# Expert weights of a mixture of experts in three places instead of two, with turns in three chains and no second load for an expert's further block

**Profile.** The page is one execution under the profiler, slowest core; times in us unless marked ns, Lnnn a source line. Parts: engine busy times, 40 slices in busy tenths (PEclk is TensorE's granted clock), DMA queues, the critical chain, the costliest instruction groups (busy, mean ns, idle before and its releaser), DMA issues.

```text
span 2063.6 us, 29109 instructions
## 1 busy us (share of the span) xinstructions
PE 1638.8 (79%) x9798; PEld 967.5 (47%) x9798; DVE 916.8 (44%) x1783; ACT 321.2 (16%) x686; POOL 282.3 (14%) x394
## 2 busy tenths in 40 slices
PE   3998897938888787788579889795778887887874
PEld 1474455834444444444237444585444444444442
DVE  3856755252333333333377565724333333333434
ACT  2242335110000000000033323602000000000000
POOL 0013220001111111111000321200111111111110
PEclk9999999958999999999889989997799999999998
DMA  8941351426999999999787124252499999999993
GB/s 264 311 140 48 111 168 59 165 77 247 406 414 403 390 407 400 396 394 394 292 269 226 42 82 144 82 204 82 144 415 389 404 388 401 401 392 407 394 422 154
DMA packets 152846, 563.71 MB, mean 273 GB/s; under 512 B 16814, under 2 KB 109214, under 8 KB 117438
## 3 DMA queue, kind: packets, MB, share of 16 engines
q1 hardware_dynamic: 137680, 539.34, 67.9%
q0 software_dynamic: 11200, 16.82, 2.6%
q10 hardware_dynamic: 3888, 6.61, 1.0%
HBM read 557.99 MB, written 24.67 MB: 282 GB/s over the span
## 4 chain that ended last, share of the span: by engine, by line
PE 45%; DMA 33%; DVE 7%; SPq 7%; issue 6%; ACT 2%; DVEq 0%; POOLq 0%; POOL 0%; ACTq 0%
PE bank L540 41%; DMA ring<-w 30%; PE bank L834 2%; DMA pool_b<-b_ada 2%; SPq L429 1%; DVE acc L1226 1%; PE bank L856 1%; SPq L504 1%; SPq L506 1%; SPq L423 1%; SPq L417 1%; DVE ring L1405 1%; ACT pool_a L1113 1%; DMA pool_a<-y_rows 1%; SPq L412 1%
## 5 line engine op out<-in xcount | busy, mean ns | idle before, releaser
L540 PE MATMUL bank<-ring,pool_a 128*64 128x256 f32 (+2 forms) x5728 | 844.0, 456 | 237.5 <-DMA ring<-w 192.2
L540 PEld LDWEIGHTS bank<-ring,pool_a 128*64 128x64 f32 (+1 forms) x5728 | 428.8, 148 | 622.8 <-issue 251.7
L1655 DVE TENSOR_SCALAR pool_a<-pool_a 128x256 f32<-128x256 f32 x70 | 20.6, 294 | 709.6 <-ACT pool_a L1142 709.6
L540 PE MATMUL bank<-hT,ring 128*128 128x512 f32 (+1 forms) x672 | 306.4, 613 | 32.9 <-DVE pool_b L1390 29.3
L540 PEld LDWEIGHTS bank<-hT,ring 128*128 128x128 f32 (+1 forms) x672 | 127.6, 193 | 195.7 <-issue 159.7
L1142 ACT ACTIVATE pool_a<-bank 128x256 f32<-128x256 f32 x70 | 26.8, 383 | 1134.6 <-PE bank L540 1134.6
L540 PE MATMUL bank<-ring,hT 128*128 128x256 f32 x768 | 168.6, 380 | 1.9 <-ACT hT L1127 1.9
L540 PEld LDWEIGHTS bank<-ring,hT 128*128 128x128 f32 x768 | 145.0, 190 | 25.6 <-issue 6.4
L1771 POOL COPY tok_now<-slot_tok 64x1 int32 (+1 forms) x70 | 12.5, 179 | 871.2 <-PE bank L834 578.0
L1656 DVE RECIPROCAL pool_a<-pool_a 128x256 f32<-128x256 f32 x70 | 122.7, 1753 | 2.4
L1667 DVE TENSOR_TENSOR pool_a<-bank,g_bc 64x512 f32<-64x512 f32 x140 | 96.4, 689 | 27.1 <-PE bank L540 26.1
(11 more groups left out here) (260 smaller groups left out, 1342.1 us busy)
## 6 DMA issues: line engine op xcount, KB each, us to landing
ring<-w SPq DMA_DIRECT2D x207, 2048.0 KB, 13.9
ring<-w_ada SPq DMA_DIRECT2D x40, 1024.0 KB, 12.1
ring<-w_in SPq DMA_DIRECT2D x24, 1024.0 KB, 5.9
pool_b<-w_ada SPq DMA_DIRECT2D x16, 1024.0 KB
ring<-w_out SPq DMA_DIRECT2D x8, 1024.0 KB, 10.4
hT<-y_rows SPq DMA_DIRECT2D x4, 1024.0 KB, 5.8
pool_a<-y_rows SPq DMA_DIRECT2D x4, 1024.0 KB, 9.9
ring<-rpb_padded ACTq DMA_DIRECT2D x16, 132.5 KB, 7.5
```

The source lines that it names most:

```text
L540: return nc.tensor.matmul(out, lhsT, rhs, start=start, stop=stop, skip_group_check=True)
```

**Timings so far.**

| what | value |
|---|---|
| median of three runs | 2065.15 us |
| profiled execution, its own time | 2065.4 us |
| its span | 2063.6 us |
| granted TensorE clock, mean | 0.921 |
| PE busy | 1638.8 us (79%) |
| DVE busy | 916.8 us (44%) |
| ACT busy / POOL busy | 321.2 / 282.3 us |
| bytes moved by DMA | 563.71 MB |

**Computes.**

```python
scores = sigmoid(h @ router_w); sel = scores + router_b     # 32 experts in 4 groups of 8
best   = argmax(sum of the two largest sel of each group)
eidx   = top-2 experts inside that group                    # 2 experts for each of 512 tokens
gw     = scores[eidx] / sum(scores[eidx])
y      = (silu(x @ w1[e]) * (x @ w3[e])) @ w2[e]            # w1, w3: 1024 x 512, w2: 512 x 1024
x      = x + g2 * sum over the two experts (gw * y)
```

**Modification.** A third place u = 2 is made of memory that the loop does not use: w1 goes to `hT`, w3 to the first 4096 columns of `pool_b`, w2 to `low`, a tile into which `pool_c`, `g1_bc` and `acc` are put together. For that the routing tables move from `pool_b` to `pool_a`. To make room in `pool_a` and PSUM, `hgT`, `sil` and `gTs` become single, and so do the banks of `turn` (0), `turn_g` (1) and `down` (5); `xg`, `y_sb` and the banks of `up` (2, 3, 4) are threefold.

The loop's turns are dealt to three chains, turn t to chain t mod 3 and place t mod 3. Each chain has its own run of experts, and an expert's overflow block is the next turn of the same chain, so its weights lie there already: `blk_real` is now 1 only where the expert of turn t differs from that of turn t-3, and the loads are left out where it is 0. The number of turns is a multiple of three: 36 in each of the two layers. Following the table of the code for the counts above, layer 1 has 32 turns with a load (without one: turn 6 for expert 3, turns 22 and 25, which repeat expert 18 and hold no tokens, and turn 35 for expert 31), and layer 2 has 33 (without one: turn 13 for expert 16, turn 17 for expert 25, and turn 22, which holds no tokens; expert 22 is cut between two chains and loaded twice, in turns 5 and 33).

```diff
-        w13 = [[ring[:, 3 * u + i, :]... for i in range(2)] for u in range(2)]
+        w_home = [[ring[:, 0, :], ring[:, 1, :], ring[:, 2, :]], [ring[:, 3, :], ring[:, 4, :], ring[:, 5, :]],
+                  [hT[:, :, :].rearrange("p k t -> p (k t)"), pool_b[:, 0:4096], low[:, :]]]
...
+                load_w3(2, l * NE + 2)
                 sp.wait_ge(tile_ready.s, tile_ready.at(l, index[("y", 3, TT - 1)] + 1))
                 load_w3(0, l * NE)
+                sp.wait_ge(tile_ready.s, tile_ready.at(l, index[("log_T",)] + 1))
+                load_w1(2, l * NE + 2)
+                for i in range(2):
+                    sp.wait_ge(xn_stored[i].s, xn_stored[i].at(l, 32))
+                load_w2(2, l * NE + 2)
                 sp.wait_ge(routed.s, routed.at(l, 1))
...
+                def next_up(u, n):
+                    e, new = turn_expert(n)
+                    sp.wait_ge(blk["up_ready"].s, turns(rounds0 * 3 + n, 3))
+                    with sp.If(new > 0):
+                        load_w1(u, e)
+                        load_w3(u, e)
+                    with sp.If(new < 1):
+                        sp.sem_inc(w_blk[u][0].s, 16)
+                        sp.sem_inc(w_blk[u][1].s, 16)
...
+                next_up(0, rounds0 * 0 + 3)
+                with sp.Fori(0, middle) as i:
+                    for u in range(3):
+                        next_down(u, i * 3 + (3 + u))
+                        next_up((u + 1) % 3, i * 3 + (4 + u))
...
                 for tt in range(TT):
-                    mm(out[:, 128:128 + NE], ones[:, :], mask[:, tt * NE:(tt + 1) * NE], tt == 0, tt == TT - 1)
...
+                    for u in range(3):
+                        up((u + 1) % 3, t + (u + 1), rnd + (u + 1) // 3)
+                        turn_g(t + u)
+                        turn((u + 2) % 3, t + (u + 2), rnd + (u + 2) // 3)
+                        down(u, t + u, rnd)
...
-                step(V.tensor_tensor(wide, again(upto_e, MAXOV), rep(iota_s[:, 0:MAXOV], NE), ALU.is_le))
-                step(V.tensor_reduce(ex[:, 0:MAXOV], wide, AX, ALU.add))
+                step(V.tensor_tensor(wide, again(line, NBLK), rep(place, NE), ALU.is_le))
+                step(V.tensor_reduce(ex, wide, AX, ALU.add))
+                V.tensor_tensor(blk_real[:, 3:NBLK], ex[:, 3:NBLK], ex[:, 0:NBLK - 3], ALU.not_equal)
...
+                    dve.wait_ge(blk["gT_ready"].s, turns(t, 1))
                     V.tensor_tensor(sil[:, 256:512], e1, bank[2 + u][:, 256:512], ALU.mult
                                     ).then_inc(blk["g_done"].s, 1)
```

More of the change, by code:

```diff
@@ L233, in build @@
         PT_sb = pool_a[:, 4096:6144].rearrange("p (u c n) -> p u c n", u=2, c=4)
[L234 to L239, removed]
+        log_T = pool_a[:, 6528:6656]
+        xg = pool_a[0:SLOTS, 0:3072].rearrange("p (u n) -> p u n", u=3)
+        hgT = pool_a[:, 3072:3584].rearrange("p (k s) -> p k s", k=KD)
+        sil = pool_a[:, 3584:4096]
+        gTs = pool_a[:, 4096:4352]
+        y_sb = pool_a[:, 4352:5888].rearrange("p (u n) -> p u n", u=3)
         kn = pool_b[:, 0:2048].rearrange("p (d t) -> p d t", d=4)
@@ L362, in amat_of, with turns @@
             return amat[:, 2 * m:2 * m + 2, :, :].rearrange("p c (d r) i -> p c d r i", r=2)[:, :, :, half, :]
-        def blocks(G, n):
-            return G + (2 + n)
+        def turns(t, back=0):
+            return t + (4 - back)
         def free_bank(pe, l, key):
@@ new lines, in modulate, with silu @@
+                def modulate(t):
+                    b = bank[0][:, :].rearrange("p (k s) -> p k s", k=KD)
+                    dve.wait_ge(blk["xg_T"].s, turns(t))
+                    dve.wait_ge(blk["up_ready"].s, turns(t, 1))
+                    own(V.tensor_tensor(hgT, b, rep(A2[:, :], SLOTS), ALU.mult), t, 1)
+                    V.tensor_tensor(hgT, hgT, rep(B2[:, :], SLOTS), ALU.add).then_inc(blk["hg_done"].s, 1)
+                def silu(u, t):
+                    dve.wait_ge(blk["up_exp"].s, turns(t))
+                    e1 = sil[:, 0:256]
+                    own(V.tensor_scalar(e1, e1, 1.0, None, ALU.add), t, 2)
+                    own(V.reciprocal(e1, e1), t, 3)
+                    own(V.tensor_tensor(e1, bank[2 + u][:, 0:256], e1, ALU.mult), t, 4)
+                    dve.wait_ge(blk["gT_ready"].s, turns(t, 1))
+                    V.tensor_tensor(sil[:, 256:512], e1, bank[2 + u][:, 256:512], ALU.mult
@@ L1682, in _ @@
-                G, pair = G0 + more * 2, pairs0 + more
-                silu(1, G + 1)
-                gate_y(0, G, pair)
-                gate_y(1, G + 1, pair)
+                    t = t0 + i * 3
+                    for u in range(3):
+                        silu((u + 1) % 3, t + (u + 1))
+                        modulate(t + (u + 2))
+                        gate_y(u, t + u)
+                t = t0 + more * 3
+                silu(1, t + 1)
+                modulate(t + 2)
+                gate_y(0, t)
@@ L1688, in _ @@
+                silu(2, t + 2)
+                gate_y(1, t + 1)
+                gate_y(2, t + 2)
                 for tt in range(TT):
```

396 lines of the change are left out of this document (190 added, 206 removed).

**After the run.** Change in run time: -4.4%.

| | before | after |
|---|---|---|
| median of the runs compared, us | 2064.68 | 1976.58 (1972.5 to 1977.06) |
| ratio, 95% interval | 1 | 0.9562 (0.9537 to 0.9586) |
| profiled execution, us (its span) | 2065.4 (2063.6) | 1976.45 (1974.7) |
| weight DMAs | 207 | 195 |
| first `up_exp` to the read-back of `y_rows`, layer 1 | 474.19 to 1020.40 = 546.2 | 475.03 to 988.34 = 513.3 |

A forecast was written before the change was run, and what follows sets the result against it. Weight transfers were taken to bound both block loops, with PE waiting. Loads -94.2, tails 0, PE's debt +4, single tiles 0 and routing +1 made -89 us, from 2065.4 to 1976 us; range 1950 to 2012.

The forecast's parts named there:

- Loads and their price: Block loops: three fewer loads of three matrices in each layer, 15.7 us each since DMA engines are full, -94.2 us.
- The moved loads: Ahead of the loops: turn 2's weights load in the routing's idle DMA time, costed at nothing, at most 10.5 us a layer.
- The hole at the loop's start: Loop start: SP still waits for block 0's down before the first w2, 19.8 us behind the first w1; it stays.
- The tails: PE's work behind the last loaded weight: +12.2 us in layer 1, -12.2 us in layer 2, net 0.
- PE's debt: Layer 1, turns 22 to 25: PE falls some 20 us behind where two turns lack loads; +4 us.
- Single tiles: Waits on single copies of hgT, sil, gTs and banks: taken as 0, bounds 0 and 4.09 us a turn.
- The reserve of 3.0 us a turn: Block loops: PE waits 3.0 us a turn for weights, so added waits up to that cost nothing.
- Routing: Ahead of the loops: fewer matmuls, larger DVE operations; +0.5 us a layer, +1 us for both, bounds -1 and +2.5 a layer.
- PE's waits: Block loops: PE's wait for loads comes down to between 30 and 50 us a layer.
- The rate: DMA rate in the loops: taken to stay, as gathers and scatters still run among the weights.
- rival 4: DMA rate in the loops changes: 428 GB/s gives 1945 us, 385 gives 2011; chance 0.15, both ways alike.

The follow-up runs named there:

- e1: Changed kernel, but every turn loads its three matrices (blk_real always 1), 33 loads in each loop instead of 29 and 30: 2064.64 us, 1.0009.
- e2: Changed kernel, but the three loads of turn 2 are issued only after the routing, not during it: 1973.5 us, 0.9564.
- e3: Changed kernel, with SP waiting for events in the order they come, up(t+1) ahead of down(t): 1950.93 us, 0.9453.
- e9: Kernel before the change, with SP waiting for up of block n-1 ahead of down of block n-2, pairs unrolled: 2035.05 us, 0.9868.
- e4: Changed kernel, with hgT and the bank of its transposes threefold again; sil, gTs and down's bank stay single: 1975.68 us, 0.9572.
- e8: Changed kernel, with the turns without tokens put behind expert 27 instead of 18, one load fewer in layer 2: 1973.76 us, 0.9564.
- e7: Kernel before the change, with two more reciprocals on DVE in silu in every turn: 2139.98 us, 1.0377.
- e6: Changed kernel, with two more reciprocals on DVE in silu in every turn: 2176.31 us, 1.0557.
- e12: Changed kernel with SP's waits in event order, modulate(1) ahead of silu(0), PAD_AT = 27, and the routing's two 1536-element operations cut in three: 1941.99 us, 0.9416.

**Where the prediction was right, and where not.**

- *Loads and their price.* Right: 12 DMAs and 25.1 MB fewer, and 15.2 to 15.7 us for a load of three matrices inside a loop, by e1, which puts four and three of them back. From `up_exp` of turn 2 to that of turn 34 in layer 1 it is 961.46 - 500.99 = 460.5 us, forecast 460.
- *The moved loads.* Right at nothing, for another reason than given: without the routing's cover they cost nothing either, since the 14 us ahead of the first up's end are free (e2).
- *The hole at the loop's start.* It "stays", as said, but was not priced. It is SP's order of waits, and with what else that order costs it is worth 10 to 15 us a layer (e3, e9), before as after, and so not a part of the change.
- *The tails.* Right to 1.3 us: behind the last weight 957.66 to 983.23 = 25.6 us in layer 1, 1936.03 to 1949.46 = 13.4 in layer 2; +12.8 and -11.5 against the earlier trace rows, forecast +12.2 and -12.2. The 0.6 us more in each is the last down, which starts after 1.10 us of idle time and not 0.47. The profile names ACT, which was done at 978.89; the wait that ended last is that for DVE's `gate_y` of the turn before, which empties down's single bank until 979.47. It is the one place where a single copy shows (1.10 us in e4 too, whose bank for down is single).

```profile
957.66 3.67 PE L564 MATMUL bank<-ring,pool_a 128*64 128x256 f32 x32 [1.25 <-DMA ring<-w]
...
979.58 3.65 PE L564 MATMUL bank<-low,pool_a 128*64 128x512 f32 x16 [1.10 <-ACT pool_a L1171]
...
1936.03 3.67 PE L564 MATMUL bank<-pool_b,pool_a 128*64 128x256 f32 x32 [1.11 <-DMA pool_b<-w]
...
1945.81 3.65 PE L564 MATMUL bank<-low,pool_a 128*64 128x512 f32 x16 [1.10 <-ACT pool_a L1171]
```

- *PE's debt.* +4 forecast, 80 x 0.07 = 5.6 us measured, where it was expected (turns 22 to 25). What it missed: the hole is there only with SP's order as it is (e3: share 1.00), and with two such turns side by side it is 11 us (e8).
- *Single tiles.* Right at nothing for hgT and its bank (e4), 0.6 us a loop for down's bank (above); `sil` and `gTs` were not tested. The row on which its upper bound rested, the wait at the loop's start, comes from DVE's order. The reserve of 3.0 us a turn held before the change (e7), but not after it (e6); it entered no term.
- *Routing.* The size was nearly right, the argument was not. Up to the first `up_exp` the change costs 0.8 us in layer 1 (474.19 to 475.03) and 0.9 in layer 2 (counted from the read-back of layer 1's `y_rows`), forecast +0.5 each. But from `slot_tok` to the first turn it is +1.9 and +1.8, over the 1.5 that the prediction allowed; `slot_tok` itself comes 0.5 and 1.5 us sooner. The prediction let the two large operations (1.76 and 1.75 us, 1.8 forecast) hide behind the gather whose landing, it said, releases the first turn. They don't: DVE's chain up to `routed` ends 2.0 and 1.8 us later behind `slot_tok`, and the first turn with it. The end of that chain before and after, and the first turn after:

```profile
458.90 0.17 DVE L1632 SCALAR_TENSOR_TENSOR pairs_f<-pool_b,pairs_f 128x1 f32<-128x1 f32 x1
```

```profile
460.43 0.15 DVE L1671 SCALAR_TENSOR_TENSOR rounds_f<-pool_a,rounds_f 128x1 f32<-128x1 f32 x1
...
462.74 1.12 PE L856 MATMUL bank<-ident,pool_a 64*128 64x64 f32 x8 [8.58 <-DMA pool_a<-xn_rows,tok_now]
```

  From the chain's end to the first turn it is 461.33 - 459.07 = 2.3 us before and 462.74 - 460.58 = 2.2 after, 2.0 and 2.0 in layer 2, and 2.2 in e12, where the gather was issued sooner. The profile puts the wait down to the gather's DMA; these distances say that it is `routed`. No run shortens the chain alone.

  Beside the first large operation stands POOL's copy of `tok_now`, which took 0.18 us in the kernel before. After, on DVE and POOL, in layer 1:

```profile
455.90 1.76 DVE L1663 TENSOR_TENSOR pool_a<-pool_a 128x1536 f32<-128x1536 f32 x1
...
456.02 1.68 POOL L1811 COPY tok_now<-slot_tok 64x1 int32<-64x1 int32 x1 [134.67 <-issue]
458.69 1.18 POOL L1814 DMA_INDIRECT pool_a<-xn_rows,tok_now  x1 [0.98 <-POOL tok_now L1811]
```

  In layer 2 the copy begins ahead of that operation and takes 0.18 us, and the first turn is late all the same.
- *PE's waits.* 55.6 us in layer 1 and 50.0 in layer 2 against 30 to 50 forecast: at and over its upper end, since PE without waits needs 12.1 us a turn and not 13.3. Not foreseen were waits for a gather, 2.4 and 7.6 us.
- *The rate.* Neither of rival 4's (428, 385): 400 GB/s in 500 to 550 us, 407 in 580 to 690, against 403 and 401 over the whole loop before. A small rise isn't excluded, as e1 and e9, with weights queued as long, have 409 and 406.

Against 1976.45 us: the sum -89 came out as -32.1 and -56.9 at the read-back of `y_rows`. Ahead of the loops it is +1.8 in both layers (forecast +1). The loops lost 32.9 + 57.8 = 90.7 us, where the terms as measured give -94.2 + 5.6 (debt) + 1.3 (tails) = -87.3. So 3.4 us of the gain have no term, and they happen to cancel the errors of the others, +1.6, +1.3 and +0.8. That the forecast met the measured time to 1 us is luck; that it lies within a few us isn't, as the main term, -94.2 us, was right in its count and in its price.

**What to carry to other kernels.**

In a loop that is bound by its loads, count the loads inside it and multiply: another buffer is worth the loads that it takes out of the loop, by holding one more when the loop starts and by letting you leave some out. With about as many loads inside the loops as before (66 for 65) it brought nothing (e1). A load left out is worth its full transfer only while the consumer is waiting when its turn comes; where two such turns stand close, look at the DMA share. Let the queue that issues loads wait for its events in the order in which they happen: that order brought 26 us in the changed kernel and 28 in the one before (e3, e9).

**What the runs showed of the hardware.**

- A copy of 64x1 on GpSimd took 1.68 us while DVE ran an operation over 1536 elements with two inputs in SBUF, and ended 0.04 us behind it (457.70 and 457.66). In e12, where that operation is cut in three, it took 0.61 us and ended at 454.92, 0.1 us behind the first piece, if this ends after a third of the 1.90 us (an estimate):

```profile
454.18 1.90 DVE L1664 TENSOR_TENSOR pool_a<-pool_a 128x512 f32<-128x512 f32 x3
```

```profile
454.31 0.61 POOL L1815 COPY tok_now<-slot_tok 64x1 int32<-64x1 int32 x1 [134.70 <-issue]
```

  The Trainium skill (SBUF — State Buffer, SBUF: two separate sides) says that DVE and GpSimd share a pair of ports that one of them holds for a whole instruction while the other is blocked fully, a DVE operation with two inputs in SBUF being such a case against a GpSimd operation that reads SBUF. By that rule the copy ends with DVE's instruction, and the trace agrees.
- With 13.9 us from a weight's issue to its landing the rate over layer 1's loop was 401 GB/s (before), with 25.9 us 406 (e9) and with 28 to 36 us 409 (e1). A gather's landing stayed, at 8.5, 8.4 and 8.8 us.
- An idle time of 3.4 to 3.5 us ahead of every up came with 1.3 us more in the up itself, 8.57 for 7.3 us (8.49 to 8.53 in e7), at a granted clock of 0.90 over the stage (e6, e7), where the changed kernel has 0.98.
